# A two-block layer: the delta rule's inverses as 64-wide diagonal parts, with attention and projections spread around them

**Profiler page.** One profiled execution on the slowest core, in us unless ns is written; L12 is line 12 of the kernel. 1 busy time (PEld: TensorE's weight loads), 2 busy tenths in 40 slices (PEclk: granted clock), 3 DMA queues, 4 the chain that ended last, 5 costly groups with the idle time before them and its releaser, 6 DMA issues.

```text
span 1041.3 us, 12517 instructions
## 1 busy us (share of the span) xinstructions
PE 960.2 (92%) x4778; PEld 674.0 (65%) x4778; DVE 549.2 (53%) x1104; ACT 311.4 (30%) x583; POOL 92.3 (9%) x136
## 2 busy tenths in 40 slices
PE   4999999998985999999789999986979999999996
PEld 3774478867745999999678876875555454454442
DVE  6699999265238455555524486674251233333234
ACT  4412121322102454444241413532133222222212
POOL 5801210000005000000000000000000000000000
PEclk9999999999995999999889999997979999999999
DMA  9521632423441455455404425020055999999971
GB/s 363 228 104 59 236 137 113 162 81 121 162 154 48 165 210 193 162 202 201 162 0 162 162 82 202 1 82 1 0 222 217 411 409 395 412 401 411 397 298 79
DMA packets 22497, 197.95 MB, mean 190 GB/s; under 512 B 2752, under 2 KB 2880, under 8 KB 4656
## 3 DMA queue, kind: packets, MB, share of 16 engines
q1 hardware_dynamic: 16128, 157.45, 38.9%
q0 software_dynamic: 6000, 38.72, 9.5%
q10 hardware_dynamic: 320, 1.11, 0.3%
HBM read 196.22 MB, written 1.05 MB: 189 GB/s over the span
## 4 chain that ended last, share of the span: by engine, by line
PE 69%; DVE 24%; ACT 3%; DMA 2%; issue 2%; ACTq 0%; DVEq 0%
PE bank L425 14%; PE bank L921 11%; PE bank L605 6%; PE bank L606 6%; PE bank L607 6%; PE bank L945 5%; PE bank L433 4%; PE bank L885 4%; PE bank L959 3%; PE bank L845 3%; DVE scan_region L1546 1%; DVE scan_region L1844 1%; DVE split L1671 1%; DVE state_region L1548 1%; DVE conv_region L1406 1%
## 5 line engine op out<-in xcount | busy, mean ns | idle before, releaser
L425 PE MATMUL bank<-hT,weight_ring 128*128 128x256 f32 (+1 forms) x768 | 171.8, 386 | 2.4 <-DMA weight_ring<-in_stream 2.4
L425 PEld LDWEIGHTS bank<-hT,weight_ring 128*128 128x128 f32 x768 | 146.6, 191 | 27.2 <-DMA weight_ring<-in_stream 2.5
L605 PE MATMUL bank<-split 128*128 128x256 f32 (+1 forms) x384 | 127.0, 331 | 15.8 <-DVE split L1671 15.8
L606 PE MATMUL bank<-split 128*128 128x256 f32 (+1 forms) x384 | 126.3, 329 | 0.0
L607 PE MATMUL bank<-split 128*128 128x256 f32 (+1 forms) x384 | 126.0, 328 | 0.0
L921 PE MATMUL bank<-weight_ring,gate_region 128*64 128x512 f32 x512 | 113.4, 595 | 0.0
L1671 DVE TENSOR_TENSOR split<-weight_ring,split 128x1024 fp32r<-128x1024 f32 x64 | 77.7, 1256 | 40.9 <-ACT split L1190 33.0
L605 PEld LDWEIGHTS bank<-split 128*128 128x128 f32 x384 | 76.9, 200 | 22.7 <-issue 13.6
L606 PEld LDWEIGHTS bank<-split 128*128 128x128 f32 x384 | 76.8, 200 | 5.2
L607 PEld LDWEIGHTS bank<-split 128*128 128x128 f32 x384 | 76.7, 200 | 5.4
L921 PEld LDWEIGHTS bank<-weight_ring,gate_region 128*64 128x64 f32 x512 | 35.3, 137 | 66.4 <-issue 64.3
(11 more groups left out here) (450 smaller groups left out, 1390.8 us busy)
## 6 DMA issues: line engine op xcount, KB each, us to landing
weight_ring<-in_stream SPq DMA_DIRECT2D x42, 2048.0 KB, 7.8
weight_ring<-in_experts_gu SPq DMA_DIRECT2D x64, 1024.0 KB, 9.0
state_region<-in_experts_dn POOLq DMA_DIRECT2D x32, 1024.0 KB, 7.8
state_region<-in_ln_g POOLq DMA_DIRECT2D x3, 512.0 KB, 4.6
state_region<-in_ln_b POOLq DMA_DIRECT2D x3, 512.0 KB, 5.4
tokA<-in_x ACTq DMA_DIRECT2D x2, 512.0 KB, 4.7
conv_region<-in_b_in POOLq DMA_DIRECT2D x1, 1024.0 KB, 10.7
out<-tokB SPq DMA_DIRECT2D x2, 512.0 KB, 2.7
```

The costliest lines, as they stand in the source:

```text
L425: last = nc.tensor.matmul(o, w[:, k, c0:c0 + P], xT[:, k, n0:n1], start=(k == 0), stop=(k == nk - 1))
L605: nc.tensor.matmul(o, l(HI), r(HI), start=start, stop=False)
L606: nc.tensor.matmul(o, l(HI), r(LO), start=False, stop=False)
```

**Starting point.**

| what | value |
|---|---|
| time, median of 3 runs | 1041.27 us (1038.71 to 1041.47) |
| the profiled execution's own time / span | 1042.98 us / 1041.3 us |
| TensorE matmul busy | 960.2 us (92%) |
| VectorE busy | 549.2 us (53%) |
| ScalarE busy | 311.4 us (30%) |
| DMA | 189 GB/s over the span, near 400 GB/s in most of the last quarter |
| chain that ended last | PE 69%, DVE 24%, ACT 3%, DMA 2%, issue 2% |

**Task.**

```python
h = rmsnorm(x, attn_norm)
mq, mk, mv, gqkv, gz, ga, gb = split(h @ w_in)
y_a = causal_attention(mq, mk, mv)              # 8 heads of 64, 256 tokens
gq, gk, gv = split(silu(causal_conv(gqkv)))
gq, gk = l2norm(gq) * 128 ** -0.5, l2norm(gk)
# delta rule, per head and chunk:
A   = where(strict, beta_i * (k_i . k_j) * decay_ij, 0)
sol = triangular_solve(I + A, [beta * v, beta * gam * k])
u   = u_v - w @ state
o   = q_dec @ state + ((q . k) * decay) @ u
state = g_last * state + k_dec^T @ u
o_b = rmsnorm(o) * silu(gz)
x = x + concat(y_a, o_b) @ w_out
# then a hierarchical mixture of experts and a last norm
```

**Change tried.**

- The inverses: each 128 x 128 matrix is taken as four 64 x 64 parts. Six levels now work on the two 64-wide diagonal parts (the lower one on partitions 64 to 127), with 16 matmuls of 64 x 64 x 64 for X, Z and ZT each in place of 8 of 128 x 128 x 128. The level's mask is put on X (VectorE reads it out of PSUM with the mask) and not on Z and ZT, and all eight matrices go in one instruction. The next level's X waits for T alone, Z also for its transpose. Level 0 needs no Z. A last step forms the off-diagonal part (8 matmuls X, 8 matmuls W), and the solutions U take two matmuls of 64 output rows each.
- The strict lower mask on A is gone; the mask on qkT moves to GpSimd in two instructions. In the stage that builds A and qkT the decay exponents are made one head ahead.
- 1 / sqrt of the norms of q and k: Sqrt on ScalarE and reciprocal on VectorE become Ln and Exp(-0.5 x) on ScalarE.
- Attention: scores of head lv + 1 are formed in level lv, and the values' product two levels later than its probabilities' level.
- Projections: of the 8 `mqk` tiles, 6 and 7 move into the stage that builds A; `mv` moves behind it, into levels 0 and 1; `gz` moves from levels 0 to 3 to levels 2 to 5; the first halves of `wout` are spread over the last level and the solutions, one row tile each.
- The norm of the delta rule's output is taken a chunk at a time, with its square on ScalarE straight from PSUM.

```diff
-            attention_qk(5, 8)
-            arrived("mv", 0)
-            attention_values(0)
+            attention_qk(5, 6)
...
             for h in range(GH):
...
+                products("kk", h, gconv[:, 4 + h, :])
+                if h in (1, 2):
+                    attention_qk(5 + h, 6 + h)
+                products("qk_", h, gconv[:, h, :])
...
+            def sub_products(o, left, right, parts=(0, 1)):
+
+                for q in range(8):
+                    for r in parts:
+                        last = nc.tensor.matmul(o[part(r), SUB * q:SUB * (q + 1)], left(q, r), right(q, r),
+                                                start=True, stop=True)
+                return last
...
             for lv in range(LEVELS):
-                for half in range(2):
-                    if lv:
-                        pe.wait_ge(S["T_ready"], 2 * lv - 1 + half)
...
+                elif lv < LEVELS - 1:
+                    pe.wait_ge(*drained("Z", lv - 1)) if lv > 1 else pe.wait_ge(S["T_init"], 1)
+                    last = sub_products(o, lambda q, r: diag(q, r, r), lambda q, r: Tm[part(r), q, :])
...
+                if lv == 1:
+                    attention_values(1, 4, KT).then_inc(*full("mv", 1))
+                    arrived("gz", 0)
+                else:
+                    attend(lv - 2)
+                if 1 < lv < 6:
+                    free("gz", lv - 2)
+                    output_gate(lv - 2, 0, 4)
+                if lv == LEVELS - 1:
+                    scores(MH - 1)
+                    mixer_out_of_heads(0)
+                pe.wait_ge(*drained("X", lv))
+                pe.wait_ge(*drained("ZT", lv - 1)) if lv > 1 else pe.wait_ge(S["T_init"], 2)
+                if lv < LEVELS - 1:
+                    o = free("Z", lv)
+                    sub_products(o, lambda q, r: Tt[part(r), q, :], lambda q, r: Xb[part(r), q, :],
+                                 (0, 1) if lv < LEVELS - 2 else (0,)).then_inc(*full("Z", lv))
+                    o = free("ZT", lv)
+                    sub_products(o, lambda q, r: Xb[part(r), q, :], lambda q, r: Tt[part(r), q, :])\
+                        .then_inc(*full("ZT", lv))
+                    scores(lv + 1)
...
+                if 1 < lv < 6:
+                    output_gate(lv - 2, 4, KT).then_inc(*full("gz", lv - 2))
                 probs_T(lv)
...
-            pe.wait_ge(*drained("av", MH - 1))
-            for k in range(4):
-                if k % 2 == 0:
-                    arrived("wout", k // 2)
-                free("wout", k)
-                mixer_out(k, True)
+            mixer_out_of_heads(3)
             pe.wait_ge(S["ob_ready"], 1)
```

On ScalarE and VectorE:

```diff
-                A(gsq[:, 2 * t:2 * t + 2, :].rearrange("p t n -> p (t n)"), bank("nq", t)[:], ACT.Sqrt, bias=eps6)\
+                A(gsq[:, 2 * t:2 * t + 2, :].rearrange("p t n -> p (t n)"), bank("nq", t)[:], ACT.Ln, bias=eps6)\
                     .then_inc(*read("nq", t))
+            for t in range(4):
+                act.wait_ge(*drained("nq", t))
+                A(gsq[:, 2 * t:2 * t + 2, :], gsq[:, 2 * t:2 * t + 2, :], ACT.Exp, scale=-0.5).then_inc(S["rnorm_ready"], 1)
...
-                link(V.reciprocal(n2, n2))
...
+                if lv < LEVELS - 1:
+                    dve.wait_ge(*filled("X", lv))
+                    V.tensor_tensor(Xb, eight("X", lv), all_eight(lvl[:, lv, :]), ALU.mult).then_inc(*read("X", lv))
...
+                    if whole:
+                        V.tensor_tensor(Tm, Tm, eight("Z", lv), ALU.subtract).then_inc(*read("Z", lv))
...
+                    if whole:
+                        V.tensor_tensor(Tt, Tt, eight("ZT", lv), ALU.subtract).then_inc(*read("ZT", lv))
...
+                logits(lv + 1)
```

More of the change, by code:

```diff
@@ L96, in bank_plan, with around @@
     order += [("Gc", 0)] + [("mqk", t) for t in range(5)]
-    order += [("nq", t) for t in range(4)] + [("mqk", t) for t in range(5, 8)]
-    order += [("mv", 0)] + [("vk", t) for t in range(2)]
+    order += [("nq", t) for t in range(4)] + [("mqk", 5)] + [("vk", t) for t in range(2)]
     for h in range(GH):
[L100 to L107, removed]
+        order += [("gb_", h), ("kk", h)] + ([("mqk", 5 + h)] if h in (1, 2) else []) + [("qk_", h)]
+    order += [("sc", 0), ("mv", 0), ("X", 0), ("mv", 1), ("sc", 1), ("pT", 0)]
+    for lv in range(1, LEVELS - 1):
+        order += [("X", lv)] + ([("av", lv - 2), ("gz", lv - 2)] if lv > 1 else [])
+        order += [("Z", lv), ("ZT", lv), ("sc", lv + 1), ("pT", lv)]
+    order += [("X", LEVELS - 1), ("av", 4), ("sc", 7)]
+    held = {(len(order) + k) % 8 for k in range(4)}
+    order += [("wout", k) for k in range(4)]
+    def around(names, held):
+        for name in names:
+            while len(order) % 8 in held:
+                order.append(None)
+            order.append(name)
+    around([("W", 0), ("pT", 6), ("av", 5), ("U1", 0), ("pT", 7), ("av", 6), ("O", 0)], held)
+    first_half = (len(order) - 1) % 8
+    around([("AU", 0), ("av", 7), ("U2", 0)], held)
+    around([("O", 1), ("obT", 0), ("obT", 1)], held | {first_half})
+    order += [("x3T", t) for t in range(KT)]
     order += [None] * ((6 - len(order)) % 8) + [("rt", 0), ("rt", 1), ("cum", 0)]
@@ L723, in _, with products @@
             pe.wait_ge(S["gnorm_ready"], 4)
+            def products(name, h, r):
+                kk = gconv[:, 4 + h, :]
+                o = free(name, h)
+                nc.tensor.matmul(o[:, 0:SEQ], kk[:, 0:P], r, start=True, stop=True)
+                nc.tensor.matmul(o[:, SEQ:SEQ + P], kk[:, P:SEQ], r[:, P:SEQ], start=True, stop=True)\
+                    .then_inc(*full(name, h))
             for h in range(GH):
-                q, kk = gconv[:, h, :], gconv[:, 4 + h, :]
                 o = free("gb_", h)
@@ L729, in _, with attention_values @@
                     .then_inc(*full("gb_", h))
[L730 to L736, removed]
+                products("kk", h, gconv[:, 4 + h, :])
+                if h in (1, 2):
+                    attention_qk(5 + h, 6 + h)
+                products("qk_", h, gconv[:, h, :])
+            def attention_values(m, k0, k1):
+                for k in range(k0, k1):
+                    last = nc.tensor.matmul(bank("mv", m)[:, :], hT[:, k, m * P:(m + 1) * P], slot("mv", 0, 512)[:, k, :],
+                                            start=(k == 0), stop=(k == KT - 1))
+                return last
             def scores(h):
@@ L809, in _, with mixer_out, mixer_out_of_heads @@
[L809 to L814, removed]
+            def mixer_out(t, k):
+                return nc.tensor.matmul(bank("wout", k)[:], mix2T[:, t, (k % 2) * P:(k % 2 + 1) * P],
+                                        slot("wout", k // 2, 512)[:, t, :], start=(t == 0), stop=(t == KT - 1))
+            def mixer_out_of_heads(t):
+                pe.wait_ge(*drained("av", 2 * t))
+                pe.wait_ge(*drained("av", 2 * t + 1))
+                for k in range(4):
+                    if t == 0:
+                        if k % 2 == 0:
+                            arrived("wout", k // 2)
+                        free("wout", k)
+                    mixer_out(t, k)
@@ new lines, in _ @@
+            scores(0)
+            arrived("mv", 0)
+            free("mv", 0)
+            attention_values(0, 0, KT).then_inc(*full("mv", 0))
+            for lv in range(LEVELS):
+                o = free("X", lv)
+                if lv == 0:
+                    for q in range(8):
+                        pe.wait_ge(S["aT_ready"], q // 2 + 1)
+                        for r in range(2):
+                            last = nc.tensor.matmul(o[part(r), SUB * q:SUB * (q + 1)], diag(q, r, r),
+                                                    ident[part(r), part(r)], start=True, stop=True)
+                elif lv < LEVELS - 1:
+                    pe.wait_ge(*drained("Z", lv - 1)) if lv > 1 else pe.wait_ge(S["T_init"], 1)
+                    last = sub_products(o, lambda q, r: diag(q, r, r), lambda q, r: Tm[part(r), q, :])
+                else:
+                    pe.wait_ge(*drained("Z", lv - 1))
+                    for q in range(8):
+                        last = nc.tensor.matmul(o[part(1), SUB * q:SUB * (q + 1)], diag(q, 0, 1), Tm[part(0), q, :],
+                                                start=True, stop=True)
+                last.then_inc(*full("X", lv))
+                if lv == 0:
+                    free("mv", 1)
+                    attention_values(1, 0, 4)
+                    scores(1)
+                    probs_T(0)
+                    continue
+                if lv == 1:
+                    attention_values(1, 4, KT).then_inc(*full("mv", 1))
+                    arrived("gz", 0)
+                else:
+                    attend(lv - 2)
[15 more added lines that the diff above has]
+                    scores(lv + 1)
+                else:
+                    o = free("W", 0)
+                    for q in range(8):
```

(167 more changed lines are left out.)

188 lines of the change are left out of this document (57 added, 131 removed).

**After the run.** New time over old: 0.971, so faster.

The changed kernel takes 1012.89 us (median; 1011.25 to 1013.69) beside 1041.03 us for the kernel before: 28.1 us less, a ratio on record of 0.971 with a 95% interval of 0.967 to 0.975 (the two medians divide to 0.973). The profiled execution has a span of 1010.8 us beside 1041.3 us, 30.5 us less. In the traces the part that the change touches is 30.2 us shorter.

The account below looks back on a forecast made before the run. From 598 us TensorE was taken as the bound, with holes waiting for VectorE. PE work of 118 to 136 us (137 before) plus some 12 us of waits turns 166 us into 131 to 150; forecast 1019 us, range 1005 to 1032.

Parts of the forecast that it names:

- The sum of TensorE's work: From 598 to 764 us, PE work was to fall from some 137 us to between 118 and 136 us.
- The likeliest time: The stretch of 166 us from 598 us was to shrink by 16 to 35 us, likeliest 22; forecast 1019 us.
- The lower of the two sums: Low end for the stretch from 598 us: 118 us of PE work and some 12 us of waits, given as 131 us.
- the upper: High end for the stretch from 598 us: 136 us of PE work and some 12 us of waits, given as 150 us.
- The price of a set of sixteen 64-wide matmuls: In the levels of the inverses, about 16.5 such sets were to cost 1.1 to 2.2 us each.
- The upper price: A set in the levels costs about 2.2 us, from tiny matmuls starting 0.07 us apart, times 32 records.
- The reason named for the lower bound: A set in the levels costs 1.1 us if cost goes with the columns and the two partition halves overlap.
- The four reciprocals: At the norm of q and k, four serial reciprocals of 3.34 us are what the products of keys wait for.
- the forecast start of that stage: The stage behind the reciprocals, with the products of keys, could begin near 603 instead of 615 us.
- The solutions: They ran at clock 0.54; filled with the output projection they should stay near full clock, worth about 5 us.
- The way to a slower kernel that was named: Many 64-wide matmuls count as little activity; clock falls to 0.5 through the levels, ending near 1050 us; slower had chance 0.06.

**Why the prediction was right in direction and range, and wrong in several steps.**

The forecast was 1019 us with a range of 1005 to 1032; measured were 1012.89 us, 28.1 us less than before.

The main cause: the inverses. They and what stands around them behind the norm of q and k and the stage that builds A carry about 24 of the 28 us: with norm, query/key tiles and value projections put back as they were, and the rest changed, the kernel still took 1018.59 us, 24.3 us less than the kernel before in the same job. No run had the smaller inverses alone. Two things lie in that. First, TensorE has less to do: the levels' products took about 21 x 1.8 = 38 us before, and after 1.08 us (level 0), 4 x 3.09, 3.1 (level 5) and 2 x 1.07 us (last step), together about 19 us. In all, TensorE's busy time in the part that the change touches (in the traces from the first sum of squares of q and k, or some 4 us later, to the end of the output projection) fell from 147.1 to 128.7 us. Second, VectorE left the chain in most levels: its work in this touched part fell from 96 to 56 us, and TensorE's holes there from 18.9 to 7.1 us. How much of the second is the mask on X, how much the passes that now serve eight matrices, and how much the attention that is formed one head ahead, no run separated.

Step by step:

- The sum of TensorE's work, forecast to fall from 137 us to between 118 and 136 us. Both ends of this rest on a start that was too low: the trace of the kernel before has 147.1 us of it (an estimate of 141 us, if the stretches at low clock are taken at full clock). The fall was 18.4 us and so near the largest that was forecast, 19 us. The two errors cancel in part, and the 128.7 us that came out lie inside 118 to 136 us partly by luck. With 137 us of work the kernel before would have had 29 us of holes; it had 18.9 us, and the changed one 7.1 us where 12 us were forecast.
- The likeliest time, 22 us less, stands for 144 us in this part; the changed kernel took 135.8 us. About 5 us of this are holes that did not come, and the rest is TensorE's work, which the 144 us put near 132 us. The lower of the two sums, 118 us of work and 12 us of holes, gives 130 and not 131 us, and the upper 148 and not 150 us.
- The price of a set of sixteen 64-wide matmuls, forecast between 1.1 and 2.2 us, with the time taken from between: it was 1.08 us for X, and 1.0 us each for Z and ZT. This term was mis-sized in the likeliest case: against a price of 1.6 us in the middle, 16 sets are some 8 us less. The upper price came from 0.07 us for each record; in these sets a record took 0.034 us. The reason named for the lower bound held: with the same matmuls ordered one half of the partitions after the other, a set took 1.82 us and the kernel 1019.65 us. The Trainium skill, in "TensorEngine Tiling (Array Packing)", section Key Properties, states that different tiles can load weights and multiply in parallel. The times of the two orders agree with that.
- The four reciprocals were said to be what the products of keys wait for in the kernel before. This step failed. The row of 3.34 us was right, but TensorE came to that point only at 614.8 us, after 17 us of projections, and the reciprocals ended at 612.1 us. So VectorE waited there for TensorE's transposes of v, and not TensorE for VectorE. With logarithm and exponential alone put into the kernel before it took 1041.15 us beside 1042.93 us, no clear change. With the projections moved as well, but 128-wide inverses, it took 1046.04 us beside 1041.54 us: the stage that builds A began 12 us earlier, but two value projections of 6.9 us each then stood in front of the levels, and the touched part took 169.6 us beside 169.1 us. Only in the changed order are the reciprocals on the path: there, putting them back cost 13.1 us (1025.98 us). So the forecast start of that stage, near 603 us, came true (601.1 us), but what it is worth hangs on where the moved work goes. The norm and the moves are one change that pays off as a whole, 4 to 7 us on top of the inverses (3.8 us by the gains over the kernel before, 5.7 us by the medians, 6.7 us in the touched part). The value projection in levels 0 and 1 fills holes that the short levels have there: with the front put back TensorE was busy for 11.8 of 17 us at that place, and in the changed kernel for all of 14 us.
- The solutions were to stay near full clock because the output projection fills them. Half right: their own small products ran at 1.00 instead of 0.54. But the granted clock was 0.59 in the 7 us just ahead of them, behind a hole of 2.4 us, and four matmuls of the output projection took 6.58 instead of 3.63 us. With these first halves of the output projection put in one piece behind the solutions, the kernel took 1014.74 us: the filler is worth 2 to 3 us (1.9 us by the medians, 2.8 us in the touched part) and not 5.
- Not in the sum at all: each solution is now eight matmuls of 64 output rows, 2.9 us where a product of the same size took 0.9 us at full clock (the chain has 1.09 and 0.89 us for the other two). Twice 2 us are 4 us that the inverses cost again. Beside the kernel before, where the two ran at the low clock and took 2.0 and 2.1 us, it is 1.7 us.
- The way to a slower kernel that was named, a granted clock of 0.5 through the levels because of many small matmuls, did not come: from 626 to 684 us it was 0.99.

**What to carry to other kernels.**

Cut small products so that neighbours in program order sit on different halves of rows and of output partitions: sixteen of 64 x 64 x 64 then cost 1.08 us instead of 1.82 us. No run separates rows from output partitions. An operation that looks serial on VectorE costs nothing while TensorE does other work that has to be done anyway; ask when TensorE itself comes to the place before counting it, and expect it on the path as soon as that other work moves away. Filler is best placed in the stages that are left with holes, as the split value projection in the two short levels, and not ahead of them, where it covers nothing.

**What the runs showed of the hardware that was not expected.**

A matmul of 64 rows and 64 output rows that alternates with one of 128 rows and 64 output rows is slow, at full clock. The chain of waits of the changed kernel, in the first solution:

```profile
...
696.40 0.36 PE bank L884 x2
696.76 0.36 PE bank L886 x2
...
```

L884 is the matmul of 64 rows and L886 that of 128; one matmul is two records. Each takes 0.36 us for 128 columns, while a 128 x 128 matmul of as many columns takes 0.22 us in the same kernel, although the two write different halves of the partitions. The Trainium skill, in "TensorEngine Tiling (Array Packing)", section Key Properties, states that changing the tiling mode, and not just the tile, drains TensorE. The times fit that, but no run here had the two kinds grouped, so it is not shown.

A logarithm followed by an exponential had a table load between them. The timeline of ScalarE in the changed kernel:

```profile
...
592.88 1.28 ACT L1312 ACT_TABLE_LOAD   x1
594.17 2.42 ACT L1312 ACTIVATE state_region<-bank,small 128x512 f32<-128x512 f32 x4
596.61 1.28 ACT L1316 ACT_TABLE_LOAD   x1
597.91 2.19 ACT L1316 ACTIVATE state_region<-state_region 128x512 f32<-128x512 f32 x4
...
```

The Trainium skill, in "ScalarE: Activation LUTs", section Table sets, has one load for this pair, as one set holds both. Here the measurement decides: there were two, and the second's 1.28 us was on the chain.

The granted clock fell on a short hole as well as on a long one. With the reciprocals put back it fell to its lower level (0.50, 1.2 GHz) in a hole of 10.8 us. In the changed kernel it was 1.00 up to a single hole of 2.4 us and 0.50 in the 3 us behind it, and with the output projection in one piece it was 0.50 over the 12.4 us behind a hole of 2.5 us.
